# One-hot tables of 128 columns, parameters loaded earlier, and a mix tile by column halves, in a two-layer decoder trunk

**Trace summary.** How to read it: one execution, slowest core, us unless ns; L and a number is a source line. 1 busy time by engine, 2 the same in 40 slices (tenths; PEclk the granted TensorE clock), 3 DMA queues, 4 the chain that set the end, 5 groups by cost and what they waited for, 6 DMA issues and landing times.

```text
span 1135.5 us, 15394 instructions
## 1 busy us (share of the span) xinstructions
PE 1110.4 (98%) x5448; PEld 879.2 (77%) x5448; DVE 830.0 (73%) x1021; ACT 655.8 (58%) x761; POOL 102.9 (9%) x104
## 2 busy tenths in 40 slices
PE   9999999899999999999999999999999999999995
PEld 8888888577777777777888888888767777777773
DVE  4554556899999989989516455436699898898985
ACT  4422323588888887953417332223558888788862
POOL 2000000021111111020000000000002111111113
PEclk9999999999999999999999999999999999999997
DMA  8925421599999999987405222430399999999985
GB/s 319 406 86 212 148 93 61 207 391 385 385 375 394 376 381 385 392 277 275 161 7 186 74 75 93 165 114 38 135 369 368 385 369 384 389 382 392 381 268 144
DMA packets 51752, 295.97 MB, mean 261 GB/s; under 512 B 8932, under 2 KB 9092, under 8 KB 22128
## 3 DMA queue, kind: packets, MB, share of 16 engines
q1 hardware_dynamic: 35520, 250.63, 57.4%
q0 software_dynamic: 9040, 20.91, 6.4%
q10 hardware_dynamic: 7136, 23.71, 5.5%
HBM read 277.07 MB, written 29.62 MB: 270 GB/s over the span
## 4 chain that ended last, share of the span: by engine, by line
PE 92%; DMA 4%; DVE 1%; ACT 1%; issue 1%; SPq 0%; ACTq 0%; DVEq 0%; POOLq 0%
PE ps L481 27%; PE ps L483 27%; PE ps L482 27%; PE ps L2023 2%; PE ps L1940 2%; DMA raw<-in_w_dense 2%; DMA X<-y_rows 1%; PE ps L2161 1%; PE ps L1850 1%; PE ps L1965 1%; PE ps L1868 1%; PE ps L2063 1%; PE ps L1839 1%; DMA y_rows<-y,odx 1%; PE ps L1891 1%
## 5 line engine op out<-in xcount | busy, mean ns | idle before, releaser
L477 DVE TENSOR_TENSOR lo<-raw,hi 128x1024 fp32r<-128x1024 f32 x320 | 377.5, 1219 | 89.7 <-ACT hi L466 88.3
L466 ACT ACTIVATE hi<-raw 128x1024 fp32r<-128x1024 f32 x320 | 326.9, 1057 | 122.8 <-PE ps L483 88.8
L481 PE MATMUL ps<-hi,xgT_hi 128*112 128x512 f32 x480 | 190.2, 396 | 0.0
L483 PE MATMUL ps<-hi,xgT_lo 128*112 128x512 f32 x480 | 188.8, 393 | 0.0
L482 PE MATMUL ps<-lo,xgT_hi 128*112 128x512 f32 x480 | 187.5, 391 | 0.0
L477 DVE TENSOR_TENSOR lo<-raw_more,hi 128x1024 fp32r<-128x1024 f32 x128 | 154.3, 1222 | 28.2 <-ACT hi L466 24.5
L466 ACT ACTIVATE hi<-raw_more 128x1024 fp32r<-128x1024 f32 x128 | 133.6, 1057 | 50.8 <-DMA raw_more<-in_w_moe 27.1
L481 PE MATMUL ps<-xT_hi,hi 128*128 128x512 f32 x320 | 126.5, 395 | 0.4 <-DVE lo L477 0.4
L482 PE MATMUL ps<-xT_lo,hi 128*128 128x512 f32 x320 | 124.6, 389 | 0.0
L483 PE MATMUL ps<-xT_hi,lo 128*128 128x512 f32 x320 | 124.6, 389 | 0.0
L483 PEld LDWEIGHTS ps<-hi,xgT_lo 128*112 128x112 f32 x480 | 83.8, 175 | 26.0
(11 more groups left out here) (215 smaller groups left out, 1478.3 us busy)
## 6 DMA issues: line engine op xcount, KB each, us to landing
raw<-in_w_moe SPq DMA_DIRECT2D x128, 1024.0 KB, 12.3
raw_more<-in_w_moe SPq DMA_DIRECT2D x64, 1024.0 KB
raw<-in_w_dense SPq DMA_DIRECT2D x39, 1024.0 KB, 4.7
y_rows<-X ACTq DMA_DIRECT2D x4, 2048.0 KB, 24.8
X<-y_rows POOLq DMA_DIRECT2D x10, 512.0 KB, 10.3
x_rows<-X ACTq DMA_DIRECT2D x8, 512.0 KB, 2.6
Y<-y_rows SPq DMA_DIRECT2D x6, 512.0 KB, 5.4
xT_raw<-in_x_t SPq DMA_DIRECT2D x4, 512.0 KB, 6.4
```

The lines of the kernel that those rows point to most:

```text
L466: nc.scalar.activation(hi[:, s, :], flat(raw_units(n)), ACT.Copy).then_inc(hi_ready, 1)
L477: eng.tensor_tensor(lo[:, s, :], flat(raw_units(n)), hi[:, s, :], ALU.subtract).then_inc(lo_ready, 1)
L481: nc.tensor.matmul(out_, a_hi, b_hi, start=first, stop=False)
L483: return nc.tensor.matmul(out_, a_lo, b_hi, start=False, stop=last)
```

**Starting point.**

- profiled execution: 1137.16 us, span 1135.5 us
- TensorE (PE) busy: 1110.4 us, 98% of the span
- VectorE (DVE) busy: 830.0 us, 73%
- ScalarE (ACT) busy: 655.8 us, 58%
- DMA, mean over the span: 261 GB/s
- 260.9 to 278.5 us, one expert of layer 0: PE busy 17.60 us, DVE 16.48 us, DMA share 1.01 at 381 GB/s
- SyncE's queue waits for `lo` (VectorE) before issuing weights: 790.4 us in all, 209 times
- TensorE waits at the sums of the end for gathered rows (`X<-y_rows`): 2.9 us, once

**Reference program.**

```python
for i in range(DEPTH):                       # DEPTH = 2, ALPHA = 4 ** 0.25
    m = short_conv_mixer(x, ...) if i % 2 == 0 else chunked_sgu_mixer(x, ...)
    x = layer_norm(ALPHA * x + m, ln_mix_g[i], ln_mix_b[i])
    f = grouped_moe(x, router_w, router_bias, w_gate[i], w_up[i], w_down[i])
    x = layer_norm(ALPHA * x + f, ln_ffn_g[i], ln_ffn_b[i])

def grouped_moe(x, ...):                     # 16 experts in 4 groups, FF 512
    scores = sigmoid(x @ router_w)           # best group by its two best experts,
    ...                                      # then the two best experts in it
    gates = normalised scores of the two     # 0 for the other 14
    for e in range(16):
        h = silu(x @ w_gate[e]) * (x @ w_up[e])
        y = y + gates[:, e:e + 1] * (h @ w_down[e])
```

**Change tried.** The one-hot tables get all 128 columns instead of 112, and their products with the tokens' parameters use all 128 and write 128 partitions. `ffn_par` is issued behind expert 1's turn, ahead of the loop, in both layers. In layer 0 the last mix tile runs all of column half 0 first and then half 1, so that VectorE adds and takes moments of half 0 while half 1 is still in the product; the tile's transposes wait by halves. In layer 1 the moments of half 0 (which was summed before) come ahead of the wait for half 1.

```diff
@@ slots_hot @@
-            return eng.tensor_tensor(out_[:, es, 0:T], iota_s[:, None, 0:T].to_broadcast([P, n, T]),
-                                     pos[:, t, es, None].to_broadcast([P, n, T]), ALU.is_equal)
+            return eng.tensor_tensor(out_[:, es, :], iota_s[:, None, :].to_broadcast([P, n, P]),
+                                     pos[:, t, es, None].to_broadcast([P, n, P]), ALU.is_equal)
@@ experts, ScalarE @@
                 turn(1)
+                params(layer, 1, ffn_par[layer])
                 with act.Fori(0, 6) as i:
                     turn(2, i)
                     turn(3, i)
-                params(layer, 1, ffn_par[layer])
@@ VectorE @@
+            def half_moments(t, h):
+                chain.post(nc.vector.bn_stats(stats[:, h, :], X[:, t, h * BANK:(h + 1) * BANK]))
             def mixed(layer, t):
-                if t < NT - 1:
-                    dve.wait_ge(mix_ready, (NT - 1) * layer + t + 1)
-                else:
-                    dve.wait_ge(unit_used, gu0(layer, 0))
...
+                def take(cols, src, n):
+                    nc.vector.scalar_tensor_tensor(out=X[:, t, cols], in0=X[:, t, cols], scalar=ALPHA, in1=src,
+                                                   op0=ALU.mult, op1=ALU.add).then_inc(mix_taken, 1)
+                    dve.wait_ge(mix_taken, n)
...
+                elif layer == 0:
+                    dve.wait_ge(mix_ready, NT)
+                    take(slice(0, BANK), ps[:, 0, :], NT)
+                    half_moments(t, 0)
+                    dve.wait_ge(unit_used, gu0(0, 0))
+                    take(slice(BANK, D), ps[:, 1, :], NT + 1)
+                    half_moments(t, 1)
+                    mean_var(t, t)
                 else:
+                    half_moments(t, 0)
+                    if t < NT - 1:
+                        dve.wait_ge(mix_ready, NT + t + 1)
+                    else:
+                        dve.wait_ge(unit_used, gu0(1, 0))
+                    take(slice(BANK, D), ps[:, 4 + t, :], NT + t + 2)
+                    half_moments(t, 1)
+                    mean_var(8 + t, t)
@@ mix, TensorE @@
-                if layer == 0:
+                if layer == 0 and t == NT - 1:
+                    steps = [(k, h, OUT0 + k) for h in range(2) for k in range(KD)]
+                elif layer == 0:
...
+                    elif layer == 0 and t == NT - 1 and m == KD - 1:
+                        ins.then_inc(mix_ready, 1)
@@ sum_by_slot @@
-                    ins = nc.tensor.matmul(ps[0:T, bank, n * e:n * (e + 1)], onehot[:, e, 0:T],
+                    ins = nc.tensor.matmul(ps[:, bank, n * e:n * (e + 1)], onehot[:, e, :],
@@ T_, TensorE @@
+                        if layer == 0 and t == NT - 1:
+                            turn_tile(t, TRB[layer], first_wait=lambda h: pe.wait_ge(mix_taken, NT + h))
+                            return
```

More of the change, by code:

```diff
@@ L1381, in mixed @@
             def mixed(layer, t):
-                if t < NT - 1:
-                    dve.wait_ge(mix_ready, (NT - 1) * layer + t + 1)
-                else:
-                    dve.wait_ge(unit_used, gu0(layer, 0))
-                if layer == 0:
+                def take(cols, src, n):
+                    nc.vector.scalar_tensor_tensor(out=X[:, t, cols], in0=X[:, t, cols], scalar=ALPHA, in1=src,
+                                                   op0=ALU.mult, op1=ALU.add).then_inc(mix_taken, 1)
+                    dve.wait_ge(mix_taken, n)
+                if layer == 0 and t < NT - 1:
+                    dve.wait_ge(mix_ready, t + 1)
                     dve.wait_ge(x_in, 16)
                     b = (6, 0)[t % 2]
-                    cols, src = slice(0, D), ps[:, b:b + 2, :].rearrange("p b n -> p (b n)")
-                else:
[L1392 to L1396, removed]
+                    take(slice(0, D), ps[:, b:b + 2, :].rearrange("p b n -> p (b n)"), t + 1)
+                    moments(t, t)
+                elif layer == 0:
[6 more added lines that the diff above has]
+                    mean_var(t, t)
+                else:
+                    half_moments(t, 0)
[6 more added lines that the diff above has]
+                    mean_var(8 + t, t)
             def route(layer, t):
@@ L1831, in mix, with turn_tile @@
                             f()
-            def turn_tile(t, bank, halves=False):
+            def turn_tile(t, bank, halves=False, first_wait=None):
                 for h in range(2):
+                    if first_wait is not None:
+                        first_wait(h)
                     if halves:
@@ L1908, in f @@
                     def f():
-                        pe.wait_ge(mix_taken, NT * layer + t + 1)
+                        if layer == 0 and t == NT - 1:
+                            turn_tile(t, TRB[layer], first_wait=lambda h: pe.wait_ge(mix_taken, NT + h))
+                            return
+                        pe.wait_ge(mix_taken, (NT + 1) * layer + t + 1)
                         turn_tile(t, TRB[layer])
```

**Effect.** Change in run time: -0.39%.

The changed kernel took 1131.74 us (median of 5 runs, 1129.37 to 1133.32) against 1137.29 us for the kernel before: a ratio of 0.9961, 95% interval 0.9946 to 0.9975. Timed again in six runs it took 1128.85 us against 1135.83 us, a ratio of 0.9938, 0.9922 to 0.9953. So it is faster by 4.4 to 7.0 us by the two ratios; the two medians of the first set lie 5.6 us apart. The profiled execution of the first set is its fastest, 1129.37 us; a stage of it is compared with the same stage of before, and the whole is read from the ratios.

The account below looks back on a forecast made before the run. TensorE, busy for 98% of the span, was taken to bound the kernel. Savings of 3.6 + 1.0 + 0.2 + 2.0 + 0.3 = 7.1 us gave 1130.4 us, between 1127.5 and 1134.0 us.

Parts of the forecast that it names:

- Tables: One-hot table products on TensorE: 128 columns make each group of sixteen about 0.45 us shorter, four groups a layer, 3.6 us.
- the products of the first ids: Table products of the first ids, where TensorE waits for VectorE anyway: nothing was counted for them.
- The mix tile by halves: Last mix tile: sum and moments move under the product, 1.0 us in layer 0; moments alone, 0.2 us in layer 1.
- The end: Wait for gathered rows after expert 13: without parameter issues and 1 MB beside the scatter, 2.0 us; layer 0 perhaps 0.3 us.
- the first step: At the end, two parameter issues of 0.81 us together stand ahead of expert 13's copy, scatter and gather.
- The other side, 1139.5 us: Table products keep 64 ns and the moved 1 MB, 2.75 us, holds up weights in both layers; no separate chance given.

**Why the prediction was right in the whole, and where its steps were not.**

The forecast was 1130.4 us, 7.1 us less, between 1127.5 and 1134.0 us; 1131.74 us and, in the second set, 1128.85 us were measured. The main cause is TensorE's own order and the wait that stops it at the end: put in alone, the products with 128 columns took 2.5 us off, the earlier parameters 3.0 us, the mix tile by halves 1.4 us, together 6.9 us, and the whole change 7.0 us in its second timing (4.4 us in its first).

**Tables, forecast 3.6 us: the mechanism right, two sizes wrong in opposite directions.** The forecast had each of eight groups of sixteen products with the one-hot tables 0.45 us shorter, and put the products of the first ids at nothing. Sixteen loads of 112 bf16 columns take 1.09 us, of 128 columns 0.47 us, so 64 ns and 25 ns apart, as two such loads of the kernel before let expect. That is 0.62 us a group; the forecast does not say why it took 0.45 us. With the products cut back to 112 columns on the same wide tables, the loads took 1.09 us again, and the kernel was 2.8 us above the whole change in its second timing. But between the products around a group only 0.39 us is won (1.05 us before, 0.66 us after), some 3.0 us in the two layers. The first 112-column load began within 0.01 us of the start of the product before it, the first 128-column load 0.23 to 0.24 us behind that start, with the weight load idle for 0.29 us. The row read for the forecast carried such an idle time in its bracket (0.26 us, "issue"), and the forecast does not name it. The products of the first ids gave some 0.2 us in each layer: from the logits' products to expert 0's products it is 10.23 us with 112 columns and 9.99 us with 128 columns on the same tables in layer 0, and 10.08 us and 9.84 us in layer 1. The kernel's time with the tables alone, 2.5 us less (1.2 to 3.6), is too coarse to tell these sizes apart; they rest on the traces. The Trainium skill, "TensorE: Matmul & The Clock Gate", section "Weight-path perf modes — Fast Weight Load (FWL) and DoubleRow", says that the fast load is on for 128 weights that are not FP32, and gives about 2x as measured. This trace agrees on the width; its loads are 64 ns and 25 ns apart, 2.6 times.

**The mix tile by halves, forecast 1.2 us: right.** With this part alone, expert 0's products start 1.1 us sooner behind the last mix tile's sum in layer 0 and 0.3 us sooner in layer 1, and the kernel took 1134.08 us against 1135.44 us, 1.4 us less (0.2 to 2.5).

**The end, forecast 2.0 us, with 0.3 us in layer 0: near in size, and the first step failed.** The forecast had two parameter issues of 0.81 us standing ahead of the copy of expert 13's output. They stood behind it: the last pass of the loop queues that copy, and the issues came after the loop. Nor did they hold it up: the copy starts 1.16 us behind TensorE's transposes with the issues there, and 1.17 us without them, both times as the split ahead of it on ScalarE ends. It is 1.16 to 1.17 us in all four traces with the issues there and in three of the four others; in the last one (1.54 us) the split itself waited 0.4 us for weights. The chain of waits had named the issues because they were the queue's last activity before the copy ended; in the changed kernel it names a register load in the same place. The Trainium skill, "Perfetto Trace Analysis", section "DVE / Act Engine Instruction (TENSOR_ADD, Activation, etc)", says that such an instruction is pushed to a wait queue and the sequencer is then free for the next. The trace agrees: the queue worked for the copy's line at 1085.17 us and issued the loads from 1085.63 us to 1086.46 us, and the copy began at 1086.07 us, when the split ahead of it was ending.

What the moved megabyte of parameters does is on the DMA: the scatter of expert 13's rows took 8.00 to 8.83 us in the four traces with the load beside it and 5.83 to 7.05 us in the four without, 2.1 us less in the mean. TensorE's wait for the gathered rows fell from 2.9 to 3.5 us to 0.9 to 1.9 us, and with it the loss of clock behind the wait, of which the forecast had nothing: granted 0.50 in the 6 us behind it before, 0.72 in the changed kernel, 1.00 with the parameters alone moved. From the scatter's start to the start of the last normalisation's last step the mean fell from 41.3 us to 37.9 us, so 3.4 us rather than 2.0 us. The end of layer 0 gave some 0.6 us with the parameters alone, where the chain runs over a load of the next weights: 15.92 to 16.09 us in the four traces with the parameters behind the loop, 14.97 to 15.77 us in the four others. Why that load is shorter is not shown. The kernel's time fell by 3.0 us with the parameters moved alone (1.8 to 4.2).

**The other side, 1139.5 us, did not come.** It needed table products that keep their 64 ns, and a moved load that holds up the weights. The products came down to 25 ns, and with the load moved one expert took 17.64 us, as 17.65 us before. So the sum of 7.1 us was met by terms that missed in both directions: the eight groups by 0.6 us too much, the first ids by some 0.4 us too little, and the end with layer 0 by 0.7 us (3.0 us for 2.3 us, by the kernel's time) or more too little. That it lies within 0.1 us of the second timing is in part luck.

**What to carry to other kernels.**

Before pricing a queue's issue that the chain of waits puts ahead of an instruction, look in the program which of the two comes first, and on the timeline at what the engine itself was doing: if it was busy under the issue, removing the issue removes nothing. A bulk load that nobody waits for yet costs where it runs beside a small transfer that somebody waits for; move it to a stage whose transfers have slack. And when short operations are made faster, price the gap between their neighbours, not their own sum: the first one may no longer start under its predecessor.

**What the runs showed of the hardware that was not expected.**

- A group of 128-column bf16 loads begins 0.23 to 0.24 us behind the start of the float32 product before it (the weight load idle for 0.29 us ahead of each of the eight groups), where 112-column loads began within 0.01 us of that start. The trace does not show why.
- The wait at the sums and the clock behind it went together: with waits of 1.7 to 3.5 us (six traces) the granted clock was 0.50 to 0.72 over the next 6 us, with waits of 0.9 and 1.2 us it stayed at 1.00. At the half level (0.50, 1.2 GHz) two products of the sums took 1.91 us that took 1.02 us later in the same trace (kernel before), so a wait cost more than its own length.
